# A hybrid recurrent and attention layer on eight cores: the steps of the first two blocks reordered, one output projection moved to the end of its block

**Profiler page.** The page is one execution under the profiler, slowest core; times in us unless marked ns, Lnnn a source line. Parts: engine busy times, 40 slices in busy tenths (PEclk is TensorE's granted clock), DMA queues, the critical chain, the costliest instruction groups (busy, mean ns, idle before and its releaser), DMA issues.

```text
span 811.5 us, 13359 instructions; the slowest of 8 cores (806.0 to 811.5 us)
## 1 busy us (share of the span) xinstructions
PE 751.4 (93%) x4476; PEld 395.7 (49%) x4476; DVE 492.8 (61%) x800; ACT 323.9 (40%) x671; POOL 195.8 (24%) x271
## 2 busy tenths in 40 slices
PE   2777798979999999999999999999999999999996
PEld 1534444434354444444454447566666644444442
DVE  7688989999957578834455574122222236667665
ACT  4578875868557278436245533112122100000000
POOL 4523622553213353203123022111100001101000
PEclk9989798989999999999999999999999999999999
DMA  7999521656396668172367625999944063324211
GB/s 155 149 191 193 159 80 41 174 150 153 91 219 137 143 151 186 45 164 73 77 145 138 175 78 164 189 180 184 185 71 76 1 234 107 105 105 132 79 71 59
DMA packets 49010, 105.66 MB, mean 130 GB/s; under 512 B 7336, under 2 KB 25512, under 8 KB 48432
## 3 DMA queue, kind: packets, MB, share of 16 engines
q0 software_dynamic: 11456, 39.59, 30.5%
q1 hardware_dynamic: 32160, 60.38, 24.0%
q10 hardware_dynamic: 5328, 4.85, 1.8%
HBM read 113.41 MB, written 31.04 MB: 178 GB/s over the span
## 4 chain that ended last, share of the span: by engine, by line
PE 80%; DVE 7%; issue 4%; DMA 3%; ACT 3%; POOL 1%; DVEq 0%; SPq 0%; ACTq 0%; POOLq 0%
PE ps L946 37%; PE ps L1190 19%; PE ps L768 8%; PE ps L781 6%; PE ps L816 5%; DMA s_wgu<-wgu 2%; PE ps L792 2%; DVE s_U L1759 1%; DVE s_bst L1658 1%; DVE s_qB L1775 1%; DMA s_Rr<-xp 1%; PE ps L826 1%; PE ps L974 1%; DVE s_scm L1868 0%; DVE s_Rr L1697 0%
## 5 line engine op out<-in xcount | busy, mean ns | idle before, releaser
L946 PE MATMUL ps<-s_hT,s_wgu 128*128 128x512 bf16 (+3 forms) x1760 | 316.6, 340 | 3.9 <-DMA s_wgu<-wgu 2.7
L946 PEld LDWEIGHTS ps<-s_hT,s_wgu 128*128 128x128 bf16 x1760 | 172.0, 98 | 139.0 <-issue 9.4
L1190 PE MATMUL ps<-s_wd,s_gT 128*128 128x512 bf16 x704 | 152.3, 379 | 1.2 <-DVE s_gT L1904 1.2
L1479 ACT ACTIVATE s_stmp<-ps 128x512 f32<-128x512 f32 (+3 forms) x110 | 56.7, 516 | 157.5 <-PE ps L946 147.4
L1904 DVE TENSOR_TENSOR s_gT<-s_stmp,ps 128x346 bf16<-128x346 f32 (+3 forms) x73 | 38.8, 532 | 127.1 <-PE ps L946 125.7
L1190 PEld LDWEIGHTS ps<-s_wd,s_gT 128*128 128x128 bf16 x704 | 68.8, 98 | 84.3 <-issue 1.7
L768 PE MATMUL ps<-s_hT,s_win 128*128 128x512 bf16 (+1 forms) x432 | 90.1, 362 | 4.1 <-ACT s_hT L1213 1.4
L631 POOL DMA_DIRECT2D s_wgu<-wgu x50 | 28.4, 568 | 191.7 <-PE ps L946 130.8
L1904 DVE TENSOR_TENSOR s_gst<-s_stmp,ps 128x512 bf16<-128x512 f32 x37 | 25.3, 683 | 78.8 <-PE ps L946 31.8
L781 PE MATMUL ps<-s_win,s_hT 128*128 128x512 bf16 x256 | 64.9, 406 | 1.5 <-DVE s_pk L1985 0.9
L768 PEld LDWEIGHTS ps<-s_hT,s_win 128*128 128x128 bf16 x432 | 38.1, 100 | 49.6 <-issue 13.8
(11 more groups left out here) (199 smaller groups left out, 932.1 us busy)
## 6 DMA issues: line engine op xcount, KB each, us to landing
s_wgu<-wgu POOLq DMA_DIRECT2D x50, 512.0 KB, 7.7
s_dres<-h_d SPq DMA_DIRECT2D x16, 512.0 KB, 3.6
y_p<-s_dres SPq DMA_DIRECT2D x32, 256.0 KB, 2.0
s_X<-xp SPq DMA_DIRECT2D x13, 512.0 KB, 7.2
h_d<-s_X SPq DMA_DIRECT2D x13, 512.0 KB, 3.1
h_d<-s_Rr SPq DMA_DIRECT2D x12, 512.0 KB, 5.5
s_wd<-wd POOLq DMA_DIRECT2D x11, 512.0 KB, 15.3
s_Rr<-h_d SPq DMA_DIRECT2D x10, 512.0 KB, 4.5
```

Source lines behind the costliest of these rows:

```text
L946: m = e.matmul(ps[:, b, 0:N], lhsT=wgu[:, x, g, k, :], rhs=hT[:, k, c0:c0 + N], start=(k == 0), stop=(k == 7))
L1190: t = e.matmul(ps[0:P, b, :], lhsT=gT[:, f, c0:c0 + P], rhs=wd[:, f, 512 * half:512 * half + 512], start=(f == 0), stop=(f == NF - 1))
L1479: e.activation(out=stmp[:, 0:N], in_=ps[:, M.bank("gu", f, t, 0), 0:N], func=AF.Silu).then_inc(*up("act_done", "ev", "gu", f, t, 0))
```

**Starting point.**

| | before |
|---|---|
| time, median of 3 runs | 814.35 us (813.83 to 815.06) |
| profiled execution, its own time | 813.09 us |
| its span on the slowest core | 811.5 us |
| TensorE (PE) busy | 751.4 us, 93% |
| VectorE (DVE) busy | 492.8 us, 61% |
| ScalarE (ACT) busy | 323.9 us, 40% |
| GpSimd (POOL) busy | 195.8 us, 24% |
| TensorE in the 40 equal slices, in tenths | 2777798979999999999999999999999999999996 |
| VectorE in the same slices | 7688989999957578834455574122222236667665 |
| chain that ended last | PE 80%, DVE 7%, issue 4%, DMA 3%, ACT 3%, POOL 1% |

**Reference program.**

```python
p = h @ w_in                      # [x | gate | q | k | v | output gate | forget-gate low rank]
u = conv4(p.x);  hs = rg_lru_scan(u);  y_lru = hs * gelu(p.gate)
# gated linear attention, per chunk of tokens, 4 heads, dk=64, dv=128:
scores = einsum('bhtd,bhsd,bhtsd->bhts', q, k, decay)          # causal
o      = scores @ v + (q * exp(b)) @ S
S      = exp(b_last) * S + (k * exp(b_last - b)).T @ v
o = o * rsqrt(mean(o * o) + RMS_EPS);  y_gla = o * gn_g * silu(output gate)
mix = concat(y_lru, y_gla) @ w_out
h = layer_norm(ALPHA * h + mix)
h = layer_norm(ALPHA * h + (silu(h @ wg) * (h @ wu)) @ wd)
```

**Modification.** In the first two blocks VectorE's list of the four steps is written out in a new order: the mask and the state update (`step`) of steps 3 and 4 stand ahead of the input norms (`fin`) and, for step 3, ahead of the fourth scan (`lscan(n, 3)`). The transpose of the second step's output (`yt(4n+1)`) moves behind the first gate projection. In the second block the output projection `wout(p + 3)` moves to the block's end, its residual addition `mix(p + 3)` to the end of VectorE's list of that block, and its norm `fin(1, 3)` stays in the third block, behind the samples' update `samp_kv`. The last input tile's norm, `fin(0, t_of(n+1, 3))`, then stands behind less work of VectorE in the second block. ScalarE's list follows: the samples' decays (`samp_decay`) move later, one of them into the third block; casts and evictions change places with gelus. The third and fourth blocks keep VectorE's steps.

```diff
@@ -722,10 +722,12 @@
             if n == 3:
                 M.same(("osm", "hl"), ("hl", 3, 3))
             load_at(n, "y2")
-            if n >= 1:
+            if n >= 2:
                 rstd(1, p + 3)
             load_at(n, "r4")
             ytk(4 * n + 3)
+            if n == 1:
+                rstd(1, p + 3)
             load_at(n, "y3")
         for i in range(4):
             rstd(1, 12 + i)
@@ -1128,9 +1130,10 @@
                 if i == 2:
                     yt(4 * n)
                 if i == 3:
-                    if n >= 1:
+                    if n >= 2:
                         wout(p + 3)
-                    yt(4 * n + 1)
+                    if n >= 2:
+                        yt(4 * n + 1)
             if n == 0:
                 w.wait_ge(*at("win", 7))
             for c in range(4):
@@ -1140,7 +1143,9 @@
                 proj(wg[c], 0, 128, hc, ps[:, b, :], "gg", n, c)
                 if c < 3:
                     fill(n, "gg%d" % c)
-                if c == 0 and n >= 1:
+                if c == 0 and n < 2:
+                    yt(4 * n + 1)
+                if (c, n) in ((2, 1), (0, 2), (0, 3)):
                     T(1, p + 1)
                 if c == 1:
                     if nx:
@@ -1155,6 +1160,8 @@
                         t = e.matmul(ps[:, b, 16 * c:16 * c + 16], lhsT=wg[c][:, k, :], rhs=hT[:, k, SM:SM + 16],
                                      start=(k == 0), stop=(k == 7))
                 t.then_inc(*up("mm_done", "mm", "ggs"))
+            if n == 1:
+                wout(p + 3)
             yt(4 * n + 3)
             if n == 2:
                 wout(16)
@@ -1503,6 +1510,8 @@
             xl(n, 3)
             exps(n, 0)
             exps(n, 1)
+            if n == 2:
+                samp_decay(1, 1)
             if n >= 2:
                 evT(1, p - 1)
             fill(n, "k")
@@ -1565,13 +1574,11 @@
                 g = 4 * n + i
                 if i >= 1:
                     square(g - 1)
-                if n == 0 and i >= 2:
-                    samp_decay(0, i - 2)
-                silu(g)
                 if n == 0 and i == 0:
                     w.wait_ge(*at("mm", "sgs"))
                     e.activation(out=sgs[:].rearrange("p h j -> p (h j)"), in_=ps[:, M.bank("sgs"), 0:64],
                                  func=AF.Silu).then_inc(*up("act_done", "ev", "sgs"))
+                silu(g)
                 fill(n, "a%d" % i)
                 if g < 15:
                     state(g + 1)
@@ -1582,28 +1589,40 @@
                     if n >= 1:
                         evT(1, p)
                     fill(n, "c1")
-                if (n, i) == (1, 2):
+                if (n, i) == (0, 2):
+                    samp_decay(0, 0)
+                if (n, i) == (1, 3):
                     samp_decay(1, 0)
-                    samp_decay(1, 1)
-                if (i, n) in ((2, 1), (1, 2), (1, 3)):
+                if i == 1 and n >= 2:
                     cast(1, p + 1)
                 if i == 3 and nx:
                     cast(0, t_of(n + 1, 2))
             square(4 * n + 3)
+            if n == 0:
+                samp_decay(0, 1)
             gelu(n, 0)
             fill(n, "gg0")
-            if n >= 1:
+            if n >= 2:
                 evT(1, p + 1)
             gelu(n, 1)
             fill(n, "gg1")
             if nx:
                 evT(0, t_of(n + 1, 2))
+            if n == 1:
+                cast(1, p + 1)
+                gelu(n, 2)
+            if nx:
                 cast(0, t_of(n + 1, 3))
-            gelu(n, 2)
+            if n != 1:
+                gelu(n, 2)
             fill(n, "gg2")
+            if n == 1:
+                evT(1, p + 1)
+                gelu(n, 3)
             if nx:
                 evT(0, t_of(n + 1, 3))
-            gelu(n, 3)
+            if n != 1:
+                gelu(n, 3)
             if n >= 1:
                 cast(1, p + 2)
             if n == 0:
@@ -1919,10 +1938,12 @@
         for n in range(NB):
             nx = n < 3
             p = 4 * (n - 1)
-            if n >= 2:
+            if n == 3:
                 fin(1, p - 1)
             if n in (1, 2):
                 samp_kv(n - 1, 0)
+            if n == 2:
+                fin(1, p - 1)
             if n == 2:
                 w.wait_ge(*at("ssq", 7))
                 e.memset(osq[:, 132:260], 1.0).then_inc(*up("dve_done", "ones2"))
@@ -1998,43 +2019,77 @@
                 w.wait_ge(*at("osn"))
                 e.tensor_tensor(out=hT[:, 4:8, SM:SM + 16], in0=ost[:], in1=osq[:, 264:328].rearrange("p (h j) -> p h j", j=NS),
                                 op=ALU.mult).then_inc(*up("dve_done", "ysg"))
-            for i in range(4):
-                g = 4 * n + i
-                if i >= 1:
-                    fill(n, "a%d" % i)
-                    mask(g)
-                    statev(g)
-                if i >= 1:
-                    osg(g - 1)
-                    rsum(g - 1)
-                if i == 1:
-                    lscan(n, 2)
-                    if n >= 2:
+            if n < 2:
+                g = 4 * n
+
+                def step(i):
+
+                    mask(g + i)
+                    statev(g + i)
+
+                def gated(i):
+
+                    osg(g + i)
+                    rsum(g + i)
+                step(1)
+                gated(0)
+                lscan(n, 2)
+                stats(0, t_of(n + 1, 2))
+                step(2)
+                gated(1)
+                if n == 1:
+                    mix(p + 2)
+                lscan(n, 3)
+                step(3)
+                if n == 1:
+                    gated(2)
+                fin(0, t_of(n + 1, 2))
+                if n == 0:
+                    gated(2)
+                ytev(g)
+                stats(0, t_of(n + 1, 3))
+                if n == 1:
+                    fin(1, p + 1)
+                    ytev(g + 1)
+                if n == 0:
+                    gated(3)
+                fin(0, t_of(n + 1, 3))
+                if n == 0:
+                    ytev(g + 1)
+                if n == 1:
+                    gated(3)
+            else:
+                for i in range(4):
+                    g = 4 * n + i
+                    if i >= 1:
+                        fill(n, "a%d" % i)
+                        mask(g)
+                        statev(g)
+                        osg(g - 1)
+                        rsum(g - 1)
+                    if i == 1:
+                        lscan(n, 2)
                         fin(1, p + 1)
-                fill(n, "b%d" % i)
-                if i == 1:
-                    if nx:
-                        stats(0, t_of(n + 1, 2))
-                    if n >= 1:
+                    fill(n, "b%d" % i)
+                    if i == 1:
+                        if nx:
+                            stats(0, t_of(n + 1, 2))
                         mix(p + 2)
-                    lscan(n, 3)
-                    fill(n, "c1")
-                if i == 2:
-                    if nx:
-                        fin(0, t_of(n + 1, 2))
-                    ytev(g - 2)
-                    if n == 1:
-                        fin(1, p + 1)
-                if i == 3:
-                    if nx:
-                        stats(0, t_of(n + 1, 3))
-                    if n >= 1:
+                        lscan(n, 3)
+                        fill(n, "c1")
+                    if i == 2:
+                        if nx:
+                            fin(0, t_of(n + 1, 2))
+                        ytev(g - 2)
+                    if i == 3:
+                        if nx:
+                            stats(0, t_of(n + 1, 3))
                         mix(p + 3)
-                    ytev(g - 2)
-            osg(4 * n + 3)
-            rsum(4 * n + 3)
-            if nx:
-                fin(0, t_of(n + 1, 3))
+                        ytev(g - 2)
+                osg(4 * n + 3)
+                rsum(4 * n + 3)
+                if nx:
+                    fin(0, t_of(n + 1, 3))
             yl(n, 0)
             fill(n, "gg0")
             yl(n, 1)
@@ -2047,6 +2102,8 @@
             yl(n, 2)
             fill(n, "gg2")
             yl(n, 3)
+            if n == 1:
+                mix(p + 3)
             ytev(4 * n + 3)
             if n == 0:
                 w.wait_ge(*at("ev", "ggs"))
```

**Outcome.** The kernel now needs 0.58% more time.

The kernel became slower: 819.66 us (median of 9 runs, 815.83 to 824.41) against 814.51 us before. The ratio is 1.0058, 95% interval 1.0041 to 1.0076. The profiled execution took 818.18 us, with a span of 816.6 us on its slowest core (core 3), and 810.6 us on its fastest. In some executions the cores of one die show a lower granted clock and take some per cent longer; all ratios and mean spans here leave those out.

A forecast was written before the change was run, and what follows sets the result against it. In the first two blocks it took VectorE, nearly full, as the bound, and TensorE from the third on. Gains of 2.5 us and 1.8 us summed to 4.3 us, giving 810.0 us, 8 times in 10 between 806.8 and 813.2.

The forecast's parts named there:

- Neither block is bound by TensorE; VectorE comes late to mask and state.: First two blocks' steps: TensorE busy 5.64 of 10 and 7.84 of 13 us, VectorE 9.69 and 11.52.
- the four waits named: TensorE's waits: 3.28 us in the first block for the second step's output; 1.61, 2.79 and 1.30 us in the second.
- Most of the 9 us of waiting goes.: First two blocks: masks and state ahead of norms, transpose behind a gate projection, remove most of TensorE's 9 us of waiting.
- the forecast gain: Whole kernel: 4.3 us, a 0.5% gain, to 810.0 us; faster by over 0.2% given chance 0.80.
- A part of the slow clock behind the waits goes too.: First two blocks: part of the slow clock goes; eight matmuls after the last wait took 3.57 us, others 1.89.
- The moved projection fills 1.0 us of waiting.: Second block's end: the output projection moved there fills 1.0 us of TensorE's waiting.
- The last norm comes some 4 us sooner.: Second block: the last input norm on VectorE comes some 4 us sooner.
- 1.8 us gained in the second block, at the third block's first convolution.: Convolution stands behind the same VectorE work; only VectorE's idle time, 1.2 us and fractions, can be gained: 1.8 us.
- 2.5 us gained in the first block.: First block's end: TensorE no longer the later engine, the next block begins when VectorE allows, 2.5 us gained.
- TensorE is the limit from the third block on and passes the difference on.: From the third block on TensorE is the limit and passes the earlier blocks' gain on.
- The way to the other side: Late residual addition, norm awaiting GpSimd and ScalarE decay stall VectorE: about 816.5 us; slower by over 0.2% overall, 0.07.
- the 6 us named: Stall of VectorE's convolutions that must be exceeded for the slower case of about 816.5 us.

**Why the prediction was wrong.**

The main cause: in the second block the order brought TensorE no sooner to the block's last input transpose, and the output projection, moved behind that transpose, made the block 2.4 us longer, on all eight cores. Before, this projection had run for nothing inside the waits of the attention steps; now its 3.45 us fill only 1.04 us of waiting. With the projection put back to its step, and all else changed, the block took 43.54 us against 43.48 before, and the kernel 0.9984 of the time before. With the projection left at the end and two entries of GpSimd's list exchanged instead, the block came to 43.4 us by the median: TensorE then came to the last input transpose 39.2 us after the block's first key transpose instead of 41.6 (one core of each), so either repair was enough. TensorE works in order, and its waits were moved, not removed: 8.3 us of idle time before, 8.6 after. The start of the third block is 1.6 us longer by the median; 1.0 to 1.1 of it is a longer wait, behind a decay of 2.43 us that now stands on ScalarE ahead of an eviction. With only the second and third block's part of the change the kernel took 1.0055 of the time before; with only the first block's part 0.9994.

That more matmuls ran at the lower clock is not the main cause. With only the later blocks changed, two cores ran the second block at a granted clock of 0.96 instead of 0.89, with 34.0 us of busy time instead of 37.2 to 37.4. The block still took 44.9 us there, 0.7 us less than on the other six and 1.4 more than before.

Point by point:

- *Neither block is bound by TensorE; VectorE comes late to mask and state.* Right in the main. Of the four waits named, those of 1.61 and 2.79 us ended with VectorE, that of 3.28 with GpSimd, which had itself waited 1.65 us for a sum of VectorE's, and that of 1.30 with ScalarE. With masks first, the fourth step's attention matmul waited 0.42 us instead of 2.79, and the first gate projection began 6.1 us sooner.
- *Most of the 9 us of waiting goes.* This step failed. TensorE's next waits stood behind work that the new order had put later: 2.29 us for VectorE's copy of a transposed output, now behind the fourth step's mask and state, 1.75 us for a residual addition, now behind the third step's mask, and 2.75 us for GpSimd, whose list was not reordered with VectorE's. The forecast looked only at the waits that were there, not at what would be the next to wait for. With two entries of GpSimd's list exchanged, the changed kernel took 0.9981 of the time before (0.9949 to 1.0013), against 1.0058. That takes back the loss, but it is not the forecast gain: the first block then took 33.6 us, 1.8 us less than before, the second 43.4, only 0.1 less. There VectorE works 41.8 of 43.4 us (41.2 of 43.5 before), so no order of the lists could have gained much. GpSimd's list exchanged and the projection put back together were not run.
- *A part of the slow clock behind the waits goes too.* It failed with it in the second block. Three projections ran slowly, 3.2 to 3.5 us instead of 1.89, where before there were one and a part of a second. The granted clock of the block fell from 0.92 to 0.89. By the two cores at 0.96, the slower clock was worth 0.7 us of the block's length.
- *The moved projection fills 1.0 us of waiting.* It does, but the sum lacked its other side: 3.45 us of matmuls that had cost nothing in their old place. This is the term that the sum left out, worth 2.4 us.
- *The last norm comes some 4 us sooner.* By half: counted from the block's first key transpose it ended at 36.8 us instead of 39.3, so 2.5 us. It did not help, because TensorE came to its transpose no earlier.
- *1.8 us gained in the second block, at the third block's first convolution.* The block was 2.4 us longer, and that convolution began 2.3 us later, counted from the block's first key transpose. VectorE's waits for the moved projection, 0.46 and 1.04 us, are 1.5 of them.
- *2.5 us gained in the first block.* By the median 0.85 us, on seven of eight cores, and 2 us lost on the eighth. There too TensorE waited for GpSimd, 2.56 us at the third step's transpose on this eighth core. With the first block's part alone three of eight cores took the long course, and the kernel 0.9994 of the time before (0.9979 to 1.0009): no gain that is clear of the noise. The last input transpose, said to come at 104.9 us before, began at 104.28; 104.9 is its end.
- *TensorE is the limit from the third block on and passes the difference on.* Right from the third block's first key transpose on: to the fourth block's low-rank projection it is 66.8 us before and 66.9 after, from there to the end 502.73 and 502.61. The third block's start was not, as the decay shows.
- *The way to the other side*, a stall of VectorE by the late residual addition and a decay ahead of evictions on ScalarE. The decay was real: 1.1 us more of waiting at one matmul. With it put back alone, that wait fell to what it was before, and the kernel took 1.003 of the time before (0.9992 to 1.0067). VectorE waited 0.46 and 1.04 us for the moved projection, not the 6 us named. The time named for this case, 816.5 us, was still too low.

What stays open: the single effects do not add. Projection and decay put back apart give 3.0 and 2.1 us of mean span, together 2.8. Which matmuls run slowly shifts with every change of the order and from core to core, and no run shows why.

**What to carry to other kernels.**

A wait on the engine that matters is removed only if the next thing that it will wait for is early as well. When one engine's list is reordered, go through the lists of all engines that hand on to it, GpSimd's too, and look for ready work behind work that is not. Work that fills a wait is free only there: before moving it, set its whole duration against the wait at the new place. And do not take a rise in busy time at a lower clock for the loss: matmuls that run slowly where the engine would otherwise wait cost little. A core on which the same stretch ran at full clock tells how much.

**What the runs showed of the hardware.**

- Slower matmuls were mostly absorbed by waiting. With only the second and third block's part of the change, the second block had 34.0 us of busy time at a granted clock of 0.96 on two cores and 37.2 to 37.4 us at 0.89 on six; it took 44.9 and 45.6 us.
- The length of the single wait did not tell the clock behind it. After a wait of 3.05 us in the third block fifteen matmuls took 5.30 us in the changed kernel; after 3.04 us at the same place sixteen took 3.61 with GpSimd's two entries exchanged. With only the later blocks changed, the two cores at 0.96 had the longest wait, 4.42 us; on the six at 0.89 none was over 3.0.
- The same program took two courses on different cores of one execution: the first block, from its first key transpose to the second block's low-rank projection, 34.6 us or 37.5 us, nothing between. In the trace of the changed kernel the courses part at the first step's output transpose, which waits for GpSimd and starts 15.9 us after the first key transpose on both. On seven cores it waited 0.73 to 0.78 us: on core 1 the projection ahead had run slowly (3.56 us) inside what would have been a wait, and the next one ran at full clock (1.89 us). On core 0 the wait was 2.42 us: the projection ahead took 1.89 us, and the next one 2.98 us for seven recorded matmuls, where it held up the fourth step.
